# Output-projection sums and first LayerNorm of a decoder layer in two column halves on 128 partitions, with other slots for the weight stream

## The edit

- The units of O and A now hold one tile of 128 rows of `w_out` for both column halves. Partitions 0 to 63 of a PSUM bank hold columns 0 to 1023 of the 64 tokens, partitions 64 to 127 hold columns 1024 to 2047, in two banks instead of four. The sums need no joining.
- `x_own` is loaded in the same halves, and VectorE adds alpha times it while it reads PSUM. The residual matmuls and the ScalarE copies are gone.
- The LayerNorm's statistics are taken per half and joined by two small matmuls (`join_first`). The scaling runs on 128 x 512 blocks, twice, all on VectorE; four 128 x 128 transposes per block feed W, whose tiles come in the order `query_tile`.
- `x1_copy` is three ScalarE copies in place of one, since later stages want all 2048 columns on both halves of the partitions.
- The head gammas `sub_g` are applied by ScalarE as it evicts the transposes, not by a VectorE operation. A small Sqrt activation is put ahead of the squares.
- There are 18 slots for all loads. The two late key slots stay in use after V, one slot of the probabilities' low part comes free after X, and the slot that held `pxT` is no longer one. `junk` of the dot products is one buffer instead of two, and the dummy matmuls (`keep_clock`) around the LayerNorm are 19 instead of 31.

```diff
@@ -63,13 +62,18 @@
 HI_SLOTS = 6
 KEY_SLOTS = 4
 SLOT_BYTES = LK * 512 * 4
-ROOMS = RAW_SLOTS + KEY_SLOTS + 6
-VALUE_ROOMS = 2
+LATE_KEY_SLOTS = 2
+ROOMS = RAW_SLOTS + KEY_SLOTS + 6 + LATE_KEY_SLOTS
 BLOCK_UNITS = KT // UK
 
 
 LOADS = ("KGGGGG" * 2 + "KGG" + "GQ" * 4 + "K" + "QQKQQKKK" + "O" * 5 + "XOXVVXVVXVVVVOO" + "A" * 8 + "W" * 16)
 UNITS = len(LOADS) * LK // UK
+
...
@@ -147,7 +152,7 @@
 
 
 FREE_AT = ([-1] * RAW_SLOTS + [at("K", 12 + n // 2) for n in range(KEY_SLOTS)]
-           + [at("O", 0)] + [at("O", 3)] * 3 + [at("O", 7), at("V", KT - 1)] + [at("K", 14)] * VALUE_ROOMS)
+           + [at("O", 0)] + [at("O", 3)] * 3 + [at("O", 7)] + [at("K", 14)] * LATE_KEY_SLOTS + [at("X", 7)])
 
 
 def load_slots():
@@ -156,8 +161,7 @@
     free = list(FREE_AT)
     slots = []
     for l in range(UNITS // 2):
-        rooms = ROOMS + (VALUE_ROOMS if 2 * l + 1 <= at("V", KT - 1) else 0)
-        slots.append(min(range(rooms), key=lambda s: free[s]))
+        slots.append(min(range(ROOMS), key=lambda s: free[s]))
         free[slots[-1]] = 2 * l + 1
     before = [max((k for k in range(l) if slots[k] == slots[l]), default=None) for l in range(len(slots))]
...
 
     homes = ([RAW + n * SLOT_BYTES for n in range(RAW_SLOTS)] + [ACTT + n * SLOT_BYTES for n in range(KEY_SLOTS)]
-             + [MISC, KT_AT, KT_AT + SLOT_BYTES, QBLK, EX, PX]
-             + [ACTT + (KEY_SLOTS + n) * SLOT_BYTES for n in range(VALUE_ROOMS)])
+             + [MISC, KT_AT, KT_AT + SLOT_BYTES, QBLK, EX]
+             + [ACTT + (KEY_SLOTS + n) * SLOT_BYTES for n in range(LATE_KEY_SLOTS)] + [PT + SLOT_BYTES])
     assert MISC + SLOT_BYTES <= PR_END and EX + SLOT_BYTES <= BIAS_END and QBLK + SLOT_BYTES <= CONV_END
     assert KT_AT + 2 * SLOT_BYTES <= PT
...
@@ -280,26 +283,26 @@
...
     keysT = place("keysT", [P, 2 * PH, NK], F32, PX + SLOT_BYTES)[0]
-    LATER = ACTT + KEY_SLOTS * SLOT_BYTES
-    gb1 = place("gb1", [OWN, 2, D], F32, PT)[0]
-    junk = place("junk", [P, 2, D], F32, PT)[0]
-    low_half, LOW_END = place("low_half", [OWN, 4, CB], F32, LATER)[0::2]
-    qpT, e_ = place("qpT", [P, 2, 4, OWN], F32, LATER)[0::2]
+    gb1 = place("gb1", [P, 2, HALF], F32, PT)[0]
+    junk = place("junk", [P, D], F32, PT)[0]
+    assert PT + 2 * SLOT_BYTES == PT_END
...
@@ -482,15 +477,6 @@
                 b = bias_t[:, h % 2, :]
                 nc.gpsimd.tensor_tensor(b, b, pad_s, ALU.add).then_inc(bias_ok, 1)
 
-            def gamma_beta():
-
-                pool.wait_ge(gb1_in, 16)
-                pool.wait_ge(ln_z, 1)
-                a = x1[0:OWN, LN_DVE * CB:D]
-                nc.gpsimd.tensor_tensor(a, a, gb1[:, 0, LN_DVE * CB:D], ALU.mult).then_inc(ln_zg, 1)
-                pool.wait_ge(ln_zg, 1)
-                nc.gpsimd.tensor_tensor(a, a, gb1[:, 1, LN_DVE * CB:D], ALU.add).then_inc(ln_yp, 1)
-
             def last_columns():
 
...
@@ -651,22 +636,24 @@
 
             def head_squares():
 
+                nc.scalar.activation(ms[:, 0:1], rsum[:, 0:1], ACT.Sqrt).then_inc(ms_ok, 1)
+                act.wait_ge(ms_ok, 1)
                 act.wait_ge(unit_used, at("V", KT - 1) + 1)
                 for i in range(HEADS // 2):
                     nc.scalar.activation(sq_junk[:, i, :], psum[:, PV_BANK, i * P:(i + 1) * P], ACT.Square,
                                          accum_out=ms[:, i:i + 1]).then_inc(ms_ok, 1)
-                act.wait_ge(ms_ok, HEADS // 2)
+                act.wait_ge(ms_ok, HEADS // 2 + 1)
                 nc.scalar.activation(ms[:, :], ms[:, :], ACT.Sqrt, scale=1.0 / P, bias=EPS).then_inc(ms_std, 1)
 
             def keep_attn():
                 act.wait_ge(attn_t, 1)
                 nc.scalar.activation(mixT[:, 0:HEADS, :], psum[:, AT_BANK, :].rearrange("p (k t) -> p k t", k=HEADS),
-                                     ACT.Copy).then_inc(mix_attn, 1)
+                                     ACT.Copy, scale=sub_g).then_inc(mix_attn, 1)
 
             def load_residual():
 
                 act.wait_ge(unit_used, at("X", 3) + 1)
-                act.dma_start(x1[0:OWN, :], x_own).then_inc(own_in, 16)
+                act.dma_start(x1[:, HALF:D], x_own).then_inc(own_in, 16)
 
             def load_last_norm():
...
-                a = x1[0:OWN, LN_DVE * CB:D]
-                nc.scalar.activation(a, a, ACT.Identity, scale=ln_rstd[:, :], bias=ln_shift[:, :]).then_inc(ln_z, 1)
+            def first_deviation():
+                act.wait_ge(ln_square, 1)
+                nc.scalar.activation(ln_rstd[:, :], ln_var[:, :], ACT.Sqrt, bias=EPS).then_inc(ln_std, 1)
 
             def last_norm():
                 act.wait_ge(y_var, 1)
@@ -704,15 +683,19 @@
                 nc.scalar.activation(y[:, cols], psum[:, ACC[1], LAST_CUTS[2] - CB:HALF - CB], ACT.Identity,
                                      scale=y_own[2][:, :], bias=y_own[3][:, :]).then_inc(y_z, 1)
 
-            def keep_x1T(c):
-                act.wait_ge(x1_t, c + 1)
-                nc.scalar.activation(x1T[:, 4 * c:4 * c + 4, :], psum[:, X1_BANKS[c], 0:4 * OWN].rearrange("p (k t) -> p k t", k=4),
+            def keep_x1T(b):
+                act.wait_ge(x1_t, b + 1)
+                both = x1T[:, :, :].rearrange("p (h b k) t -> p b k h t", h=2, b=2)
+                nc.scalar.activation(both[:, b, :, :, :], psum[:, X1_BANKS[b], :].rearrange("p (k h t) -> p k h t", k=4, h=2),
                                      ACT.Copy).then_inc(x1T_ok, 1)
 
             def x1_copy():
-                for c in range(4):
-                    wait_normed(act, c)
-                nc.scalar.activation(x1[OWN:P, :], x1[0:OWN, :], ACT.Copy).then_inc(x1_twin, 1)
+                act.wait_ge(ln_y, 2)
+                act.wait_ge(x1_t, 2)
+                nc.scalar.activation(x1[OWN:P, HALF:D], x1[OWN:P, 0:HALF], ACT.Copy).then_inc(x1_twin, 1)
+                nc.scalar.activation(x1[0:OWN, HALF:D], x1[OWN:P, 0:HALF], ACT.Copy).then_inc(x1_twin, 1)
+                act.wait_ge(x1_twin, 2)
+                nc.scalar.activation(x1[OWN:P, 0:HALF], x1[0:OWN, 0:HALF], ACT.Copy).then_inc(x1_twin, 1)
 
             def keep_queries2(g):
 
@@ -787,11 +770,9 @@
             then("V", 15, head_squares)
             then("V", 15, load_sub_keys)
             then("O", 15, keep_attn)
-            for cb in range(4):
-                then("A", 4 * cb + 3, low_rows, cb)
-            then("W", 5, centre)
-            for c in range(4):
-                then("W", 5, keep_x1T, c)
...
@@ -921,26 +902,25 @@
                                                 start=False, stop=(kt == KT - 1 and h >= HEADS - 2))
                 last.then_inc(unit_used, 1)
 
-            def rows_unit(u, part, cb, r):
-
+            def rows_unit(u, part, b, r):
+
+                w = unit_raw(u)
+                l = u * UK // LK
                 if part == 0 and r == 0:
                     pe.wait_ge(mix_conv, CT)
                     pe.wait_ge(qs_ok, 2)
                 if part == 1 and r == 0:
                     pe.wait_ge(mix_attn, 1)
-                own_unit(u, (CT if part == 0 else 0) + r * UK, ACC[cb], lambda kt: mixT[:, kt, :], part == 0 and r == 0, part == 1 and r == 3)
-
-            def add_residual(banks):
-
-                pe.wait_ge(own_in, 16)
-                pe.wait_ge(alpha_ok, 1)
-                for cb in banks:
-                    nc.tensor.matmul(psum[0:OWN, ACC[cb], :], alpha_id[:, 0:OWN], x1[0:OWN, cb * CB:(cb + 1) * CB], start=False, stop=False)
+                pe.wait_ge(raw_in[slot_of[l]], 16 * slot_of[:l + 1].count(slot_of[l]))
+                for h in range(2):
+                    last = nc.tensor.matmul(psum[h * OWN:(h + 1) * OWN, ACC[b], :], mixT[:, (CT if part == 0 else 0) + r, :], w[:, h, :],
+                                            start=(part == 0 and r == 0), stop=(part == 1 and r == CT - 1))
+                last.then_inc(unit_used, 1)
 
             def wq_unit(u, i, r):
                 if i == 0:
-                    pe.wait_ge(x1T_ok, r // 2 + 1)
-                own_unit(u, r * UK, ACC[i], lambda kt: x1T[:, kt, :], r == 0, r == BLOCK_UNITS - 1)
+                    pe.wait_ge(x1T_ok, r // 4 + 1)
+                own_unit(u, query_tile(r), ACC[i], lambda kt: x1T[:, kt, :], r == 0, r == BLOCK_UNITS - 1)
 
             def glu_transposes(i, part):
                 pe.wait_ge(glu_out, 2 * i + part + 1)
@@ -989,8 +969,8 @@
                 last.then_inc(p_ps, 1)
 
             def attn_transposes():
-                pe.wait_ge(attn_ok, 1)
                 for i in range(HEADS // 2):
+                    pe.wait_ge(attn_ok, i // 2 + 1)
                     last = nc.tensor.transpose(psum[:, AT_BANK, i * P:(i + 1) * P], attn[:, i * P:(i + 1) * P], ident[:, :])
                 last.then_inc(attn_t, 1)
 
@@ -999,11 +979,19 @@
                 for _ in range(n):
                     nc.tensor.matmul(psum[:, bank, 0:P], ones[:, :], ones[:, :], start=True, stop=True)
 
-            def x1_transposes(c):
-                wait_normed(pe, c)
+            def join_first():
+
```

(174 more changed lines are left out.)

15 lines of the change are left out of this document (1 added, 14 removed).

## What the kernel has to compute

```python
proj = x @ w_in                                   # q | k | v | glu columns, x is 512 x 2048, f32
attn = _diff_attention(q, k, v, lam, rel_bias)    # 8 heads
attn = (_rms_norm(attn, subln_g) * (1.0 - lambda_init)).reshape(B, S, D_ATTN)
conv = _conformer_conv(glu_in, b_glu, conv_w, conv_b, conv_ln_g, conv_ln_b)
mix = concatenate([attn, conv], axis=-1) @ w_out  # 2048 x 2048
x = _layer_norm(DEEPNORM_ALPHA * x + mix, ln1_g, ln1_b)
# _peer: per token 8 heads, 16 experts each, chosen by top-k over product keys
q = x @ wq                                        # 2048 x 2048
u = u_table[e]                                    # 128 rows of 8 KB per token
act = gelu(einsum('td,thkd->thk', x, u))
ffn = einsum('thk,thkd->td', g * act, v_table[e])
x = _layer_norm(DEEPNORM_ALPHA * x + ffn, ln2_g, ln2_b)
```

## Where the time went without the edit

| | |
|---|---|
| median of 3 runs | 722.93 us (722.61 to 724.29) |
| profiled execution, its own time | 722.97 us |
| its span, slowest core (core 6) | 721.2 us (cores 716.4 to 721.2) |
| PE busy | 520.5 us (72%) |
| DVE busy | 371.6 us (52%) |
| ACT busy | 141.2 us (20%) |
| POOL busy | 148.4 us (21%) |
| DMA | 225.43 MB, mean 313 GB/s |

### Its profile

One profiled execution on the slowest core, in us unless ns is written; L12 is line 12 of the kernel. 1 busy time (PEld: TensorE's weight loads), 2 busy tenths in 40 slices (PEclk: granted clock), 3 DMA queues, 4 the chain that ended last, 5 costly groups with the idle time before them and its releaser, 6 DMA issues.

```text
span 721.2 us, 5954 instructions; the slowest of 8 cores (716.4 to 721.2 us)
## 1 busy us (share of the span) xinstructions
PE 520.5 (72%) x2178; PEld 261.8 (36%) x2178; DVE 371.6 (52%) x674; ACT 141.2 (20%) x250; POOL 148.4 (21%) x152
## 2 busy tenths in 40 slices
PE   7899998999999999928755555555555555555553
PEld 6677655678478845303211111111111111111111
DVE  3776899787411006445584845744444443443444
ACT  4565444325432121201010100100000000000001
POOL 1001000010000001136243433433323323333301
PEclk9999999999999999978955656565756566656578
DMA  8999998459999699999999999999999999999993
GB/s 241 334 339 298 322 338 283 136 165 267 331 344 341 234 310 330 348 330 340 334 334 341 339 335 338 339 342 337 334 345 342 331 336 324 340 344 340 339 333 130
DMA packets 33517, 225.43 MB, mean 313 GB/s; under 512 B 3912, under 2 KB 4936, under 8 KB 7120
## 3 DMA queue, kind: packets, MB, share of 16 engines
q0 software_dynamic: 18432, 134.23, 54.5%
q1 hardware_dynamic: 12768, 84.15, 34.9%
q10 hardware_dynamic: 2288, 6.67, 4.1%
HBM read 224.49 MB, written 0.54 MB: 312 GB/s over the span
## 4 chain that ended last, share of the span: by engine, by line
DMA 48%; PE 33%; DVE 8%; issue 7%; POOL 2%; ACT 1%; POOLq 0%; DVEq 0%; ACTq 0%
DMA raw<-peer_u,idx 41%; PE psum L847 6%; PE psum L896 6%; PE psum L870 6%; PE psum L834 5%; DMA raw<-peer_v,idx 4%; DMA raw<-weights 4%; PE psum L860 3%; POOL raw L508 2%; PE psum L919 2%; PE psum L1000 1%; PE psum L977 1%; PE psum L987 1%; DVE junk L1411 1%; DVE conv_pr L1203 1%
## 5 line engine op out<-in xcount | busy, mean ns | idle before, releaser
L1102 PE MATMUL psum<-raw,spread 128*64 128x512 f32 x512 | 203.5, 940 | 161.7 <-DMA raw<-peer_v,idx 144.8
L1411 DVE SCALAR_TENSOR_TENSOR junk<-raw,x 128x2048 f32<-128x2048 f32 x64 | 146.6, 2291 | 176.6 <-DMA raw<-peer_u,idx 176.6
L1102 PEld LDWEIGHTS psum<-raw,spread 128*64 128x64 f32 x512 | 50.3, 191 | 314.2 <-DVE spread L1420 179.0
L508 POOL DMA_INDIRECT raw<-peer_u,idx x64 | 60.3, 943 | 247.4 <-DVE junk L1411 219.8
L1133 DVE TENSOR_TENSOR raw_low<-raw,hi 128x1024 fp32r<-128x1024 f32 x56 | 67.3, 1237 | 46.0 <-ACT hi L558 45.7
L811 ACT ACTIVATE gelu<-dots 128x1 f32<-128x1 f32 x64 | 12.6, 202 | 344.0 <-DVE junk L1411 343.9
L508 POOL DMA_INDIRECT raw<-peer_v,idx x64 | 71.1, 1111 | 19.5 <-issue 19.5
L558 ACT ACTIVATE hi<-raw 128x1024 fp32r<-128x1024 f32 x56 | 56.7, 1055 | 46.5 <-DMA raw<-weights 39.8
L847 PE MATMUL psum<-actT,hi 128*128 128x512 f32 x128 | 42.7, 416 | 2.5 <-DVE raw_low L1133 2.5
L834 PE MATMUL psum<-actT,hi 128*128 128x512 f32 x128 | 40.1, 394 | 5.9 <-issue 3.3
L483 POOL TENSOR_TENSOR bias_t<-bias_t,pars 128x512 f32<-128x512 f32 x8 | 9.3, 1161 | 170.2 <-DMA bias_t<-bias_rows 170.2
(11 more groups left out here) (180 smaller groups left out, 517.6 us busy)
## 6 DMA issues: line engine op xcount, KB each, us to landing
raw<-weights SPq DMA_DIRECT2D x71, 1024.0 KB, 15.1
raw<-x_loads SPq DMA_DIRECT2D x4, 1024.0 KB, 14.8
x_rest<-x_restT SPq DMA_DIRECT2D x3, 832.0 KB, 16.7
bias_t<-bias_rows ACTq DMA_DIRECT2D x16, 128.0 KB, 7.7
raw<-weights SPq DMA_DIRECT2D x2, 512.0 KB, 9.1
gb<-gb_second ACTq DMA_DIRECT2D x1, 1024.0 KB, 6.8
gb<-gb_first ACTq DMA_DIRECT2D x1, 1024.0 KB, 14.7
keysT<-keys_t ACTq DMA_DIRECT2D x1, 1024.0 KB, 11.5
```

The source lines that it names most:

```text
L508: nc.gpsimd.indirect_dma_start(row_buffer(slots[s]), None, table[0], bass.IndirectOffsetOnAxis(idx[:, j:j + 1], 0)).then_inc(arrived[s], 16)
L1102: last = nc.tensor.matmul(psum[h * OWN:(h + 1) * OWN, ACC[b], :], spread[:, j % SPREADS, :], row_buffer(v_slots[j % len(v_slots)])[:, (2 * ...
L1411: nc.vector.scalar_tensor_tensor(junk[:, j % 2, :], row_buffer(u_slots[s]), 1.0, x1[:, :], ALU.mult, ALU.mult, accum_out=dots[:, j:j + 1]) ...
```

## On the chip

Run time went down by 0.77%.

| | before | after |
|---|---|---|
| median of all executions, same chip | 723.19 us | 718.26 us |
| ratio of after to before | | 0.9923 (95%: 0.9908 to 0.9939), 5.6 us less |
| profiled execution, its own time | 722.97 us | 717.34 us |
| its span, slowest core | 721.2 us | 715.5 us |
| PE busy | 520.5 us | 516.0 us |

A forecast was written before the change was run, and what follows sets the result against it. TensorE was taken to bound up to V's end, then the DMA engines to the last gather. 722.9 less 6.7 us of regained DMA time is 716.2; with 0.8 us allowed for incomplete recovery, 717.0 us, range 714.6 to 720.8.

The forecast's parts named there:

- The bound: Whole kernel: TensorE bounds up to V's end, full DMA engines from there to the last gather.
- shorter engine work around the LayerNorm: Between V and the first indices: worth nothing by itself; only DMA time no longer lost moves the end.
- The size: Near V's end: three 5 us stretches lose 6.7 us of transfer, about 2.3 MB at 337 GB/s; nearly all returns.
- a part not regained: Idle DMA time near V's end: 0.8 us allowed for a loss not fully closed.
- three slots as 3 MB: Loads of A and W near V's end: three more slots take 3 MB, more than the 2.3 MB lost.
- indices earlier by as much: Before the first gathers: indices must come about as much earlier as the 2.3 MB; engine work gives 5 to 6 us.
- this backlog: At 310 to 320 us: weights still queued, with W unfinished and DMA share 0.97, a margin.
- The way to slower: First dot products: chained x1 copies and single junk buffer delay them, u-row slots stay full, about 725 us; slower 0.06.

## Review

### Why the prediction was right, and which of its steps were not

**The bound.** The prediction said that TensorE bounds the kernel up to V's end (257 us) and the DMA engines from there to the last gather, so that shorter engine work around the LayerNorm is worth nothing by itself. The part on engine work held. With the change's engine work and the slots of before, the first index came as early behind V's end as with the full change (37.7 us, against 44.6 us before), and the ratio was 0.9982 (0.9968 to 0.9997); with the one slot that comes free at X's end added, it was 1.0007. So 6.9 us of shorter engine work alone were worth 1.3 us by the one run and nothing by the other. One half of the reading was too wide: TensorE never rests only from 200 us on (57.0 us busy from 200 to 257 us, but 188.4 of the 200 us before).

**The main cause.** The change is 5.6 us faster (0.9923, 0.9908 to 0.9939) because the DMA engines no longer stand idle at V's end, the end of the value products near 257 us. From 230 to 260 us 10.07 MB move instead of 8.09 MB, and 1.98 MB are 5.9 us at the 337 GB/s of the gathers. Two of the three slots do it, the late key slots: they take the last two loads of A, the last weights of the output projection, and all loads of W behind them, the weights of the query projection, find their slots earlier. With these two alone, the third slot as late as before, the ratio was 0.9916 (0.9899 to 0.9932); with the old slots nearly the whole gain was gone (0.9982).

**The size.** The prediction read the idle DMA time from three windows as 6.7 us and allowed 0.8 us for a part not regained, 717.0 us in all from 722.9, a gain of 5.9 us. The measured gain is 5.6 us (4.4 to 6.7). In the profiles, the last gather lands 6.0 us earlier and the tail behind it is about 0.3 us longer (some 11.2 against 10.9 us).

**The step that missed: three slots as 3 MB.** The prediction counted each of the three slots as 1 MB of earlier transfer. In fact only two act. SyncE issues loads in order and stands through the last step of X, the products of the attention maps with x, 11.1 us of TensorE work (239 to 250 us) in which no slot comes free; a slot helps only if its load can be issued ahead of that wait. The slot that is released by X's last unit cannot: alone it moved 7.96 MB from 230 to 260 us and gave a ratio of 1.0007. That the total came out right was luck in this step: two slots, 2 MB, nearly cover the 2.3 MB that were missing. Had the change brought only the third slot, the same step would have forecast 3 us and been wrong. The Trainium skill, DMA: Bandwidth & Descriptors, section on the anatomy of one DMA (told there for GpSimd's path), says that "any semaphore wait happens on the issuing sequencer before dispatch"; the trace agrees for SyncE's loads, with SyncE's single wait of 14.4 us in the kernel before, gone with the two slots.

**The step that asked for too much: indices earlier by as much.** The prediction said that the refill lasts only if the first indices come about as much earlier as the weights, and took 5 to 6 us for that; they came 6.9 us earlier, counted from V's end. Not all of it was needed. With 25 dummy matmuls ahead of A the first index came 4.7 us later again, and the ratio was 0.9926, against 0.9923 of the change. The indices have a margin: at the first gather, 296 us, 2.79 MB of SyncE's queue were still to come, of which 0.25 MB are the output's and 2.5 MB weights, 7.5 us at 337 GB/s. From an index to the first data of its gather it takes 2.8 us (307.19 to 310 us in the run with 51 dummies), which leaves 4.7 us. The delays agree: an index held back by 10.5 us cost 5.4 us, and one held back by 21.9 us cost 17.8 us, so 4 to 5 us are free and the rest passes through. The old engine work is 6.9 us longer, some 2 us past that margin. So by this estimate, from the delayed runs, about 2 of the 5.6 us hang on the shorter engine work as well, and the two slots alone would have brought some 3.6 us. The old engine code was not run with the new slots, so that split is not shown.

The prediction named this backlog as a margin too, but read it from a row that does not show it: at 310 to 320 us of the kernel before the DMA share of 0.97 is mostly gathers, 2.78 MB against 0.43 MB on the queue of SyncE's loads.

**The way to slower did not come.** The prediction feared that the three chained copies of x1 and the single junk buffer of the dot products would leave the four slots of `peer_u` rows full. The copies took 1.05, 1.05 and 1.06 us (291.3 to 294.6 us), done before the first gather, and the DMA share among the gathers is 0.99 in both kernels.

**What stays open.** With the slots of before the new engine code measured 0.9982, and with one ineffective slot more 1.0007, though both move the same bytes at V's end. The two intervals just touch (0.9968 to 0.9997 and 0.9995 to 1.0019), and no cause for the difference of 0.25% was found in their traces. What the engine work is worth with the old slots lies about between these two, from 1.3 us less to 0.5 us more; with the new slots it is the estimate of 2 us above.

### What to carry to other kernels

Where DMA is the bound of a long later stage, look for every stretch before it in which the DMA share falls, and price a change first by the bytes it lets through there, not by the engine work that it saves. Count a buffer only if its load can be issued before the wait at which the in-order issuing engine gets stuck: two slots free ahead of an 11 us step brought the whole 5.6 us, with the engine work shortened too, and a third that came free at the step's end nothing. Then compute how long the queued transfers last beyond the first result that the next stage needs, less the time from an index to its first data, since up to that margin (here 4 to 5 us) engine time is free and past it each microsecond counts in full.

### What the runs showed of the hardware

- A dummy matmul of 128x128 by 128 columns in f32 shows as two records: 25, 51 and 102 of them took 5.58, 11.39 and 22.78 us of TensorE at the full clock, 0.223 us each. Reading the record's time as the instruction's gave a delay of twice the intended size.
- In the run with 11.4 us of dummy matmuls the first gather was issued at 307.63 us, and the share of 0.01 from 305 to 310 us shows that hardly a byte came within 2.4 us of it.
- A core's transfer rate is not one number. From 230 to 235 us the slowest core of the kernel before moved 401 GB/s at a DMA share of 1.01, and the other seven moved 387 to 418 GB/s, but for one with 303; among the gathers the slowest core moved 337 GB/s at a share of 0.99. By the Trainium skill, HBM Reference, section on specifications, two cores share a domain's bandwidth and each gets about 358 GB/s when both stream, one alone more. The gathers stay below that figure; this stretch does not agree with it, as seven of the eight cores are above it in the same 5 us, counted from each core's own start. Why is not shown.
- The table load for Sqrt (1.28 us) ran in V's time once a small Sqrt was put ahead of the squares: before, it stood between the squares and the root.
